# Scaling v by token on ScalarE, head by head, instead of on VectorE

**Trace summary.** One profiled execution on the slowest core, in us unless ns is written; L12 is line 12 of the kernel. 1 busy time (PEld: TensorE's weight loads), 2 busy tenths in 40 slices (PEclk: granted clock), 3 DMA queues, 4 the chain that ended last, 5 costly groups with the idle time before them and its releaser, 6 DMA issues.

```text
span 1078.9 us, 21849 instructions; the slowest of 8 cores (1069.5 to 1078.9 us)
## 1 busy us (share of the span) xinstructions
PE 884.5 (82%) x7024; PEld 553.0 (51%) x7024; DVE 568.0 (53%) x1030; ACT 479.6 (44%) x1115; POOL 214.8 (20%) x481
## 2 busy tenths in 40 slices
PE   0274787776778987788778999999999999999996
PEld 0232454443444544345543666666666656666663
DVE  1167688666876687776654333425353435343323
ACT  2257567636666555654565323232333232332311
POOL 5034244222231133323322000001000000000000
PEclk9997899898898999899989999999999999999999
DMA  8999765533001020225910940102020201010000
GB/s 165 190 174 159 108 109 76 76 65 74 20 21 41 2 39 5 37 41 76 164 38 7 183 86 21 60 1 80 1 79 1 80 1 69 11 52 29 9 32 39
DMA packets 42252, 67.90 MB, mean 63 GB/s; under 512 B 4000, under 2 KB 29728, under 8 KB 42144
## 3 DMA queue, kind: packets, MB, share of 16 engines
q0 software_dynamic: 32352, 38.82, 25.3%
q1 hardware_dynamic: 9792, 27.70, 7.9%
HBM read 96.93 MB, written 8.39 MB: 98 GB/s over the span
## 4 chain that ended last, share of the span: by engine, by line
PE 61%; issue 11%; DVE 9%; ACT 9%; DMA 5%; POOL 3%; another core or an unknown queue 1%; DVEq 1%; ACTq 0%; POOLq 0%
PE pb L974 21%; PE pb L993 16%; PE pb L810 11%; PE pb L822 4%; DMA arena<-w_ada 3%; DVE arena L1270 2%; ACT arena L1011 2%; ACT arena L1008 2%; DMA arena<-w_out 1%; PE pb L915 1%; DVE arena L1375 1%; PE pb L859 1%; POOL arena L1442 1%; PE ptb L754 1%
## 5 line engine op out<-in xcount | busy, mean ns | idle before, releaser
L810 PE MATMUL pb<-arena 128*128 128x512 bf16 x896 | 245.3, 407 | 11.6 <-DMA arena<-w_in 9.2
L974 PE MATMUL pb<-arena 128*128 128x256 bf16 x2048 | 228.6, 273 | 1.8 <-DVE arena L1319 1.8
L993 PE MATMUL pb<-arena 128*128 128x512 bf16 x1024 | 228.4, 379 | 0.0
L974 PEld LDWEIGHTS pb<-arena 128*128 128x128 bf16 x2048 | 200.3, 98 | 31.8 <-issue 2.2
L1157 ACT ACTIVATE arena<-pb 128x512 f32<-128x512 f32 x128 | 76.4, 597 | 257.8 <-PE pb L974 240.6
L1399 DVE TENSOR_TENSOR arena<-arena 128x512 bf16<-128x512 f32 x128 | 87.6, 692 | 174.8 <-ACT arena L1157 174.8
L993 PEld LDWEIGHTS pb<-arena 128*128 128x128 bf16 x1024 | 99.6, 98 | 110.9
L1270 DVE SCALAR_TENSOR_TENSOR arena<-arena 128x512 f32<-128x512 f32 x144 | 108.6, 765 | 35.5 <-ACT arena L1055 31.7
L810 PEld LDWEIGHTS pb<-arena 128*128 128x128 bf16 x896 | 81.7, 103 | 85.0 <-issue 32.1
L1440 POOL TENSOR_SCALAR arena<-arena 128x1 f32<-128x1 f32 x64 | 15.0, 234 | 472.1 <-DVE arena L1407 193.2
L822 PE MATMUL pb<-arena 128*128 128x512 bf16 x256 | 69.5, 408 | 6.5 <-DVE arena L1315 5.8
(11 more groups left out here) (171 smaller groups left out, 1198.3 us busy)
## 6 DMA issues: line engine op xcount, KB each, us to landing
arena<-x SPq DMA_DIRECT2D x32, 512.0 KB, 4.8
arena<-w_ff POOLq DMA_DIRECT2D x16, 1024.0 KB, 17.7
arena<-w_ada POOLq DMA_DIRECT2D x12, 1024.0 KB, 17.4
out<-arena SPq DMA_DIRECT2D x16, 512.0 KB, 2.6
arena<-w_in POOLq DMA_DIRECT2D x7, 1024.0 KB, 75.8
arena<-w_out POOLq DMA_DIRECT2D x2, 1024.0 KB, 13.4
arena<-b_ada SPq DMA_DIRECT2D x4, 256.0 KB, 11.6
arena<-w_post SPq DMA_DIRECT2D x2, 256.0 KB, 12.9
```

The source lines that it names most:

```text
L810: i = pe.matmul(ps, lhsT=lhsT, rhs=rhs, start=(kc == 0), stop=(kc == 7))
L974: i = pe.matmul(pbanks[n % 2][:, j * 256:(j + 1) * 256], lhsT=w[:, kc, c0:c0 + 128], rhs=yT[:, kc, g * 256:(g + 1) * 256], start=(kc == 0) ...
L993: i = pe.matmul(pbanks[2 + 2 * t + nh], lhsT=hidT[b % 2][:, f, t * 128:(t + 1) * 128], rhs=ff2_s[:, fc, nh * 512:(nh + 1) * 512], start=(f ...
```

**Timings so far.**

| | before |
|---|---|
| time, median of 3 runs | 1081.93 us |
| the profiled execution's own time | 1080.57 us |
| its span on the slowest core | 1078.9 us |
| TensorE busy (of the span) | 884.5 us (82%) |
| VectorE busy | 568.0 us (53%) |
| ScalarE busy | 479.6 us (44%) |
| GpSimd busy | 214.8 us (20%) |
| chain of waits, shares of the span | TensorE 61%, issue 11%, VectorE 9%, ScalarE 9%, DMA 5%, GpSimd 3% |

**Task.**

```python
q, k = l2norm(q), l2norm(k)
k_beta = k * beta[..., None]
v_beta = v * beta[..., None]
m = jnp.where(tri_strict, einsum('nbhid,nbhjd->nbhij', k_beta, k) * decay, 0.0)
t_inv = triangular_solve(m + eye, eye)
u = t_inv @ v_beta
w = t_inv @ (k_beta * exp(g_cum))
# chunk by chunk:
v_new = u_c - w_c @ state
o_c   = (q_c * exp(g_c)) @ state + attn_c @ v_new
state = state * exp(g_last) + (k_c * exp(g_last - g_c)).T @ v_new
```

**Change tried.** The multiplication of v by token moves from VectorE to ScalarE. VectorE's single operation over 4 heads becomes four activations of 128x128 with a scale by partition, in ScalarE's part of step 2, which waits until VectorE has finished k by token. The next user of the bank, and the subtraction at step 19, wait for ScalarE's mark in place of VectorE's.

```diff
-ACT_MARKS = ["egr", "DT", "X0"]
+ACT_MARKS = ["egr", "vtok", "DT", "X0"]
...
-DVE_MARKS = ["kdec", "vtok", "BT", "att", "W0", "Y1", "qke"] + ["Y%d" % _k for _k in range(2, 7)] + ["r", "S", "ov", "on", "onz"]
+DVE_MARKS = ["kdec", "BT", "att", "W0", "Y1", "qke"] + ["Y%d" % _k for _k in range(2, 7)] + ["r", "S", "ov", "on", "onz"]
...
                 elif was == "dn":
-                    pe.wait_ge(*(act_mark(j, "oc") if act_side else dve_mark(j, "vtok")))
+                    pe.wait_ge(*act_mark(j, "oc" if act_side else "vtok"))
...
+                    qkv = qkvT[g % 2]
                     if step == 1:
                         act.wait_ge(*pe_mark(t, "gr"))
                         act.activation(out=B.egr, in_=set_bank(t, "gr"), func=AF.Exp).then_inc(inc, 1)
+                    elif step == 2:
+                        act.wait_ge(*dve_mark(t, "kdec"))
+                        for h in range(NH):
+                            c = t % GT * 8 + 4 + h
+                            i = act.activation(out=qkv[:, 8 + h, t % GT * 128:(t % GT + 1) * 128], in_=ptbs[1][:, 512 + h * 128:640 + h * 128], func=AF.Identity, scale=G.vks[:, c:c + 1])
+                        i.then_inc(inc, 1)
...
                         dve.wait_ge(*pe_mark(t, "tr"))
                         dve.wait_ge(gb_act, GBA * (g + 1))
-                        for c, dst in enumerate((v4(B.kdec), qkv[:, 8:12, cols])):
-                            dve.tensor_tensor(out=dst, in0=v4(ptbs[1][:, c * 512:(c + 1) * 512]), in1=bc_inner(G.vks[:, t % GT * 8 + c * 4:t % GT * 8 + c * 4 + 4]), op=ALU.mult).then_inc(inc, 1)
+                        dve.tensor_tensor(out=v4(B.kdec), in0=v4(ptbs[1][:, 0:512]), in1=bc_inner(G.vks[:, t % GT * 8:t % GT * 8 + 4]), op=ALU.mult).then_inc(inc, 1)
...
                         dve.wait_ge(*pe_mark(t, "s1"))
-                        dve.wait_ge(*dve_mark(t, "vtok"))
+                        dve.wait_ge(*act_mark(t, "vtok"))
```

**Outcome.** The edit hardly moved the run time (+0.4%).

The changed kernel takes 1086.36 us (median of 10 runs) against 1082.18 us for the kernel before (10 runs beside it): ratio 1.004, with a 95% interval of 1.0027 to 1.0052. It is slower by about 4 us, and clear of the noise.

A forecast was written before the change was run, and what follows sets the result against it. No engine is full; the order of work bounds the part between about 110 and 540 us. A relief of 2.3 us and a cost of 3.7 us nearly cancel, with TensorE's waits tipping to a small gain: 1080.5 us, range 1075 to 1087.

The forecast's parts named there:

- likeliest case: Whole kernel: the same time as before, chance 0.37, against faster 0.36 and slower 0.27.
- both terms of the sum: Between about 110 and 540 us: VectorE's relief gives 2.3 us, ScalarE's addition costs 3.7 us; taken as nearly cancelling.
- The relief: VectorE's list: 16 operations of 685 ns, 11.0 us, go away; at roughly a fifth this gives 2.3 us.
- The cost on ScalarE: ScalarE's list: 16 x 1.14 = 18.2 us more work; at roughly a fifth this costs 3.7 us.
- The sign: By TensorE's waits, 22.6 us for the masked product, VectorE weighs more than ScalarE, turning the balance to a small gain.
- Little of either lies on the path.: Tile steps: v's reader comes many steps later; exponentials start up to 1.1 us later, but their first reader waits for TensorE.
- The way to the other side: ScalarE stands at the new step, projections wait behind: 0.4 us in 16 tiles, 6 us, 1088 us; slower 0.27.

**Why the prediction was wrong.**

The prediction was 1080.5 us, a gain of about 1.4 us, with no change as its likeliest case by a hair. Measured were 1086.36 us against 1082.18, a loss of 4.2 us or 0.4%. The range, 1075 to 1087, held the time, but only just; both terms of the sum were too small, and the way in which the cost arises was missed.

**The main cause, outright.** In ScalarE's list the new step makes two delays one after the other: it stands until VectorE has finished k by token (17.2 us in all, 15 times), and then works for 1.14 us per tile. ScalarE's own waits behind that step take in either delay, but not both. What stands behind is then late: the exponentials of the tile, which empty a bank that TensorE needs for its next products, and casts of other tiles that TensorE's products read. With VectorE's multiplication left out and only the stand added, the kernel took 0.9935 of the time before; with only the work added 0.9947; with both, one behind the other, 1.0044. The last two differ in one wait.

**The relief.** The prediction priced 11.0 us less on VectorE (9.6 us in the trace, as two multiplications in a row overlap) by VectorE's share of the chain of waits, a fifth, and got 2.3 us. With that multiplication left out, and nothing put in its place, the kernel gained 0.67%, about 7.2 us. The term was too small by a factor of three: a share of the chain says how much of the chain an engine holds on average, not how much of its list sits ahead of someone who waits.

**The cost on ScalarE.** It was priced the same way: 18.2 us of work times a fifth, 3.7 us. The work was sized well (18.3 us in the trace). The price was not: against the kernel with the relief alone the change lost about 11.6 us. The failed step is that the cost was taken as a rate per microsecond of work. It is not a rate: the work added to the kernel before cost 0.06%, within the noise, and with VectorE relieved the same work behind the stand cost 1.1% (0.9933 to 1.0044).

**The sign.** By these two terms, 3.7 less 2.3 us, the change would have lost 1.4 us. The prediction turned that into a gain because TensorE waited 22.6 us for VectorE's masked product ahead of the first inversion step (L889). That wait was no lever: it was 22.4 us with the relief alone and 23.2 us in the changed kernel (core 0).

**"Little of either lies on the path."** The prediction followed what the exponentials produce, and found their first reader on VectorE some six microseconds later. That was true for the tile shown, and it is not where the waits on TensorE arose. It did not ask who needs what the exponentials release: the bank that they read. In the kernel before nobody waited for them; in the changed kernel TensorE waited 4.6 us for them, in 8 places (core 0). Nor did it ask what else stands behind the new step in ScalarE's list: casts of the tiles ahead, whose inversion is under way at that moment. TensorE's wait for such a cast ahead of one inversion product (L900) grew from 1.0 to 3.3 us (core 0).

**The way to the other side.** The prediction named the stand as the strongest way to a slower kernel, at 0.4 us per tile, with the projections waiting behind it. The stand was real and longer: 17.2 / 16 = 1.1 us per tile. But added alone to the kernel before it cost nothing (ratio 1.0001), and the projections' products waited 0.0 us before and after. In the runs made it cost time only in series with the work, and most of the waits listed above were those of inversion products. The prediction kept the stand in this rival and the work in its sum, and never added the two.

The listed waits for exponentials and casts are a part of the 11.6 us, not all of it. In the interleaved part TensorE was idle 104.2 us in the changed kernel and 95.7 us with the relief alone; it was also busy longer over the same instructions (386.7 and 383.1 us), part of them at the lower of its two clock levels. Why it was busy longer was not settled. That the series is the cause rests on the pair of runs that differ in whether the four activations wait for VectorE. The series without the relief was not run. What the longer hold of the transposition bank costs in the change by itself was not measured either: TensorE waited 2.2 us for it, once, where it had waited 1.6 us, once, before (core 0).

**What to carry to other kernels.**

When work moves to another engine's list, add up the whole delay that it puts in front of the next item there, the wait at its head and the work, and compare that sum with the slack of each item behind it. Here two delays that were free one by one cost more together than the move brought, and pricing by busy time or by a share of the chain sees neither the slack nor its end. For every item behind, ask what it produces and also which buffer it sets free, for that is what the next engine may be waiting for.

**What the runs showed of the hardware.**

A scaled activation of 128x128 took 368 ns from PSUM (median, in the change) and 386 ns from SBUF (median, in the run that left VectorE's multiplication out and had ScalarE scale the identity matrix behind its wait for VectorE); four in a row took 1.14 us from PSUM, so they overlap. The Trainium skill, "Perfetto Trace Analysis", section "Optimizing Scalar/DVE Operations", gives ScalarE a larger access overhead for SBUF than for PSUM; these rows agree in direction, with a difference of 18 ns. On VectorE one scaling of four heads (128x512, from PSUM) took 0.68 us, and two in a row 1.28 us.
